# A third rank of experts on split matmuls, a new order of VectorE's work beside the experts, and the quad's units moved behind other experts

## The edit

Rank 2 joins the split ranks. The quad's four input units, loaded and used behind the four experts of rank 1 before, go behind experts 2 and 4 of rank 1 and 1 and 2 of rank 2; the quad's own step moves from before rank 2's first expert's to before its third's. All "in" pieces of the next expert are now rounded and subtracted behind the tanh (two of them stood ahead of it where the step before was split too), and the "out" pieces of the expert ahead of the quad's step go into the quad's step. VectorE's adds of the first two scatters go ahead of the pieces, those of the other two behind the first two pieces.

```diff
-SPLIT_RANKS = (0, 1)
+SPLIT_RANKS = (0, 1, 2)
...
+FOUR_BEHIND = ((1, 1), (1, 3), (2, 0), (2, 1))
...
-    ins, outs = [], []
-    for e in range(PER_GROUP):
-        u_in = add("in", 1, e, 0)
-        ins.append(add("in", 7, 0, e))
-        one(1, e, u_in, add("out", 1, e, 0))
-    for e in range(PER_GROUP):
-        u_in = add("in", 2, e, 0)
-        if e == 0:
-            four(7, ins, [add("out", 7, 0, part) for part in range(2)])
-        one(2, e, u_in, add("out", 2, e, 0))
-    return units, hidden
+    ins, outs, parts = [], [], {}
+    for rank in (1, 2):
+        for e in range(PER_GROUP):
+            u_in = add("in", rank, e, 0)
+            if (rank, e) == (2, 2):
+                four(7, ins, [add("out", 7, 0, part) for part in range(2)])
+            if (rank, e) in FOUR_BEHIND:
+                parts[len(hidden)] = len(ins)
+                ins.append(add("in", 7, 0, len(ins)))
+            one(rank, e, u_in, add("out", rank, e, 0))
+    return units, hidden, parts
...
-        FOUR_AT = FOUR - PER_GROUP
+        FOUR_AT = min(FOUR_PARTS)
...
         for x, n in enumerate(EXPERT_STARTS):
-            early = 2 if SPLIT_STEP[n - 1] else 0
-            BEFORE_TANH[n - 1] += [(x, "in", q) for q in range(early)]
-            AFTER_TANH[n - 1] = [(x, "in", q) for q in range(early, 4)] + AFTER_TANH[n - 1]
-            AFTER_TANH[n] += [(x, "out", q) for q in range(4)]
+            AFTER_TANH[n - 1] = [(x, "in", q) for q in range(4)] + AFTER_TANH[n - 1]
+            (BEFORE_TANH[FOUR] if n == FOUR - 1 else AFTER_TANH[n]).extend((x, "out", q) for q in range(4))
...
+                    for step in SCATTERS[n][:2]:
+                        add(*step)
                     if n < N_HIDDEN:
-                        for piece in AFTER_TANH[n]:
+                        for piece in AFTER_TANH[n][:2]:
+                            subtract_piece(piece)
+                    for step in SCATTERS[n][2:]:
+                        add(*step)
+                    if n < N_HIDDEN:
+                        for piece in AFTER_TANH[n][2:]:
                             subtract_piece(piece)
                     if n == N_HIDDEN and L < LAYERS - 1:
                         subtracts(L + 1, 0, 1)
-                    for step in SCATTERS[n]:
-                        add(*step)
...
-                    if FOUR_AT <= n < FOUR:
-                        four_part(n - FOUR_AT)
+                    if n in FOUR_PARTS:
+                        four_part(FOUR_PARTS[n])
```

More of the change, by code:

```diff
@@ L655, in build_program @@
         J_PT2 = [jobs.take(6 + i % 2)[0] for i in range(5)]
-        MOE_UNITS, HIDDEN = expert_order()
+        MOE_UNITS, HIDDEN, FOUR_PARTS = expert_order()
         N_UNITS, N_HIDDEN = len(MOE_UNITS), len(HIDDEN)
```

## The computation

```python
def grouped_moe(x, w_router, router_bias, w1, w3, w2):
    ...
    def expert_block(args):
        xb, e = args
        hid = jax.nn.silu(xb @ w1[e]) * (xb @ w3[e])     # 1024 -> 256 + 256
        return hid @ w2[e]                               # 256 -> 1024
    ...
    y = jnp.zeros((t, d), x.dtype).at[tok].add(ys[dest] * gate_sorted[:, None])
    return y.reshape(b, s_len, d)
```

## Baseline

| | before |
|---|---|
| median of 3 runs | 2334.89 us (2332.27 to 2334.97) |
| the profiled execution, its own time | 2338.21 us |
| its span | 2336.1 us |
| mean granted TensorE clock | 0.966 |
| TensorE busy (PE) | 2163.9 us, 93% of the span |
| VectorE busy (DVE) | 1081.3 us, 46% |
| ScalarE busy (ACT) | 696.5 us, 30% |

### Profiler output for the unedited kernel

One profiled execution on the slowest core, in us unless ns is written; L12 is line 12 of the kernel. 1 busy time (PEld: TensorE's weight loads), 2 busy tenths in 40 slices (PEclk: granted clock), 3 DMA queues, 4 the chain that ended last, 5 costly groups with the idle time before them and its releaser, 6 DMA issues.

```text
span 2336.1 us, 27478 instructions
## 1 busy us (share of the span) xinstructions
PE 2163.9 (93%) x11288; PEld 1630.4 (70%) x11288; DVE 1081.3 (46%) x1669; ACT 696.5 (30%) x1101; POOL 60.9 (3%) x98
## 2 busy tenths in 40 slices
PE   5999999999997889999999989998899999899987
PEld 3667778756686659979998754555499987545553
DVE  3333332526442236556645642354466466424543
ACT  3111222312211124443543311233235432112330
POOL 0000000100000000000000200000000002000000
PEclk9999999999997899999999989999999999899999
DMA  9555331222221135535433168889454331689892
GB/s 369 240 220 220 145 134 59 102 93 79 102 109 37 36 129 189 194 114 179 149 127 127 67 246 328 362 342 369 163 172 156 109 127 67 254 328 362 342 368 108
DMA packets 53884, 433.52 MB, mean 186 GB/s; under 512 B 7169, under 2 KB 8449, under 8 KB 17537
## 3 DMA queue, kind: packets, MB, share of 16 engines
q1 hardware_dynamic: 49904, 423.35, 47.0%
q10 hardware_dynamic: 3856, 8.42, 1.0%
HBM read 430.71 MB, written 1.05 MB: 185 GB/s over the span
## 4 chain that ended last, share of the span: by engine, by line
PE 57%; issue 35%; DVE 4%; DMA 1%; ACT 1%; DVEq 1%; POOL 0%; POOLq 0%; SPq 0%; ACTq 0%
PE bank L2725 25%; PE bank L2718 9%; PE bank L3428 5%; PE bank L3426 4%; PE bank L3483 3%; PE bank L3481 2%; PE bank L2662 1%; PE bank L3496 1%; PE bank L3352 1%; PE bank L2869 1%; PE bank L2827 1%; DVE ring_lo L2587 1%; DMA ring<-in_early 1%; DMA ring<-in_l_moe_in 1%; PE bank L3458 1%
## 5 line engine op out<-in xcount | busy, mean ns | idle before, releaser
L2725 PE MATMUL bank<-X_HI,ring_lo 128*128 128x256 f32 x1472 | 269.2, 284 | 2.1 <-issue 2.1
L2725 PE MATMUL bank<-HT_HI,W_HI 128*128 128x512 f32 (+1 forms) x704 | 240.2, 341 | 9.3 <-DVE ring_lo L1769 5.1
L2725 PE MATMUL bank<-HT_HI,ring_lo 128*128 128x512 f32 (+1 forms) x704 | 240.8, 342 | 0.0
L2725 PE MATMUL bank<-HT_LO,W_HI 128*128 128x512 f32 (+1 forms) x704 | 238.9, 339 | 0.0
L2725 PEld LDWEIGHTS bank<-X_HI,ring_lo 128*128 128x128 f32 x1472 | 229.5, 190 | 3.9 <-issue 3.8
L1135 ACT ACTIVATE W_HI<-ring 128x2048 fp32r<-128x2048 f32 x66 | 126.4, 1915 | 295.6 <-PE bank L2725 227.1
L2725 PE MATMUL bank<-HT_LO,ring_lo 128*128 128x256 f32 x736 | 208.1, 283 | 0.0
L1769 DVE TENSOR_TENSOR ring_lo<-ring,W_HI 128x2048 fp32r<-128x2048 f32 x66 | 151.1, 2289 | 55.3 <-ACT W_HI L1135 55.3
L2126 DVE TENSOR_TENSOR ring_lo<-ring,ring_lo 128x2048 fp32r<-128x2048 f32 (+2 forms) x64 | 143.3, 2247 | 44.1 <-ACT ring_lo L1329 43.0
L2725 PEld LDWEIGHTS bank<-HT_HI,W_HI 128*128 128x128 f32 x704 | 133.9, 190 | 36.7 <-issue 17.1
L2725 PEld LDWEIGHTS bank<-HT_HI,ring_lo 128*128 128x128 f32 x704 | 135.2, 192 | 14.7
(11 more groups left out here) (547 smaller groups left out, 3634.6 us busy)
## 6 DMA issues: line engine op xcount, KB each, us to landing
ring<-in_early SPq DMA_DIRECT2D x64, 2048.0 KB, 7.9
ring<-in_l_moe_in SPq DMA_DIRECT2D x38, 2048.0 KB, 13.3
ring<-in_l_dense SPq DMA_DIRECT2D x62, 1024.0 KB, 4.9
ring<-in_l_moe_out SPq DMA_DIRECT2D x12, 2048.0 KB, 13.5
slot<-in_l_moe_in SPq DMA_DIRECT2D x10, 2048.0 KB, 9.9
HT<-in_l_moe_in SPq DMA_DIRECT2D x8, 2048.0 KB, 10.7
slot_xg<-in_l_moe_in SPq DMA_DIRECT2D x8, 2048.0 KB, 11.4
ring<-in_l_moe_out SPq DMA_DIRECT2D x14, 1024.0 KB, 11.8
```

The lines of the kernel that those rows point to most:

```text
L2725: last = mm(out, a, b, start=start and n == 0, stop=stop and n == 2)
```

## Expected

The prediction took TensorE to set the time, nearly without gaps except two waits per layer for VectorE. It summed 16 + 12 + 3 - 4 = 27 us, so about 2308 us, 8 times in 10 between 2296 and 2322.

## Timing with the edit

The edit saved 1.0% of the run time.

| | before | after |
|---|---|---|
| median | 2334.93 us (2332.27 to 2335.80, 4 runs) | 2309.78 us (2308.62 to 2312.01, 4 runs) |
| ratio to before | 1 | 0.9895 (95% interval 0.9878 to 0.9912) |
| the profiled execution: its time, its span | 2338.21, 2336.1 us | 2308.62, 2306.8 us |
| TensorE, VectorE, ScalarE busy | 2163.9, 1081.3, 696.5 us | 2141.4, 1140.8, 744.6 us |
| mean granted TensorE clock | 0.966 | 0.971 |

The account below looks back on a forecast made before the run.

Parts of the forecast that it names:

- The split of rank 2 saves 16 us, and VectorE and ScalarE keep up: Rank 2's matmuls: each expert saves about 2.0 us of TensorE, four experts in two layers 16 us; feeding engines keep up.
- half busy: VectorE and ScalarE beside rank 1: only about half busy, so expected to manage rank 2's pieces with little to spare.
- the transfers 4 us: Unit transfers, at their limit in places: a faster TensorE asks earlier and later steps may wait; 4 us taken back.
- VectorE's order gives 12 us: Scatters' waits for VectorE: adds ahead of pieces remove most of a 5.37 us wait and lower clock; about 6 us a layer.
- The quad's step keeps its wait; 3 us: At the quad's step: its 3.43 us wait stays in kind, less 1 to 2 us a layer; 3 us in the sum.
- The strongest way to the other side: Rank 2's experts: pieces started behind the tanh come too late, 4 us wait each, lower clock; about 2345 us; slower 0.04.

## Afterwards

### Why the time came out as forecast, and the reasons did not

The main cause: the gain of 25 us comes from VectorE's order and from the steps' new places, and none of it, as far as these runs resolve, from the split of rank 2. With rank 2 left in float32 and the rest of the change in place, the kernel took 2308.27 us against 2309.78 for the whole change (ratios to before 0.9889 and 0.9895, intervals that overlap nearly whole). Moving VectorE's adds ahead of the pieces gave 12.6 us by itself (2324.31 us). The prediction's total, 27 us, was near by luck: its largest term, 16 us, was worth nothing, the quad's term of 3 us was worth about 14 with rank 2 in float32, and the two errors cancelled.

- **"The split of rank 2 saves 16 us, and VectorE and ScalarE keep up."** This is the step that failed. The saving on TensorE is real: half an up matmul takes 2.78 us split and 3.43 us in float32, in traces of the same steps, which with the down matmul is 8 us a layer. All of it is given back. In the first layer of the changed kernel TensorE waits 0.96, 1.81, 0.81 and 0.89 us for rank 2's pieces, and 3.33 us at the last step; the last down matmul then takes 4.63 us at the low clock, where the one behind the wait of 1.81 us took 3.03. That is 9.4 us; the float32 rank 2 has waits of 1.6 us in all in these places. The net, 7.8 us, is about what the matmuls save. The prediction read "half busy" off two short stretches, one beside rank 1 without an "out" piece in it, the other beside a float32 expert; in the changed kernel VectorE was busy 10.69 of 11.70 us beside rank 1 and 18.59 of 24 us in rank 2. More than the share of busy time it is the chain that counts: there is one set of high parts, so rounding starts only after the tanh of the expert before (or the last use of the set), and at a layer's last step no up matmul is left to hide it.
- **What ate it was that chain, together with late transfers.** With rank 2's matmuls split but nothing rounded or subtracted for it (stale high parts in place of both parts), the kernel took 2298.90 us, 10.9 less than the changed one and 9.4 less than with rank 2 in float32. The transfers have a part in two of the waits above: ahead of the 0.96 and the 0.89 us ScalarE was free and had waited 3.37 and 1.98 us for the unit, and the chain then added 2.46 us before TensorE could start. With nothing rounded, a transfer held TensorE itself for 2.28 us in the first layer, and half an up matmul behind it took 4.42 us in place of 2.78, most of it at the low clock. The prediction gave the transfers 4 us. No run brings the units earlier and keeps the pieces, so how the loss divides between chain and transfers stays open.
- **"VectorE's order gives 12 us."** Right. Alone it took the kernel before to 2324.31 us, 12.6 us less; with the adds back behind the pieces the changed kernel took 17 us more (2326.63 us). The Trainium skill says in "PSUM — Partial Sum Buffer", section Engine vs sequencer instructions, that the queues of ScalarE and VectorE are strict FIFO. The traces agree: an add that needed nothing but a scatter's result held the next scatter for 5.37 us, because pieces stood ahead of it in VectorE's program. The mechanism was not whole, though: with the order alone 1.91 us of the wait stayed, as the tanh behind which the adds stand waited for two pieces whose unit was 5.39 us late. In the changed kernel all pieces stand behind the tanh.
- **"The quad's step keeps its wait; 3 us."** Under-sized. With float32 in rank 2, the new places (and with them all "in" pieces behind the tanh) are worth the difference between 0.9948 and 0.9889, about 14 us. Two effects are read from the first layer's traces: rank 1's last down matmul has an up matmul of rank 2 ahead of it, so its wait of 3.43 us and the low clock behind it (with the order alone 5.49 us for a down matmul of 2.8) are gone but for a wait of 0.56, 5.5 us; and the rest of the adds' wait, with its clock, 3.5 us (1.91, and 1.55 more in the matmuls behind it). Together that is 9.0 us, and the first layer's stretch fell by 9.1 from the order alone to order and places. For the second effect the order about the tanh is enough: with the quad in its old places and the rest of the change kept, a unit of rank 1 was still 2.88 us late, and no scatter waited for an add. With rank 2 split the places are worth only some 6 us (2316.35 us with the old ones): the quad's step then waits 1.81 us for pieces in its old place and in its new one, so moving it removes less.
- **"The strongest way to the other side: pieces too late, 2345 us."** This mechanism was the one at work, at about 1 us for each expert rather than 4, with the new order and places, and the clock stayed at 1.00 behind those waits (from 1613 to 1650 us). With the split alone it was worse than feared: 2358.27 us, as the pieces of rank 2 also pushed VectorE's adds back (waits of 5.90 and 3.91 us at its scatters).

### What to carry to other kernels

Time saved on the busiest engine counts only as far as the engines that feed it have a chain that is shorter than what is left: before splitting one more stage, follow one item from its transfer through rounding, subtracting and the buffers that it must wait for, and look at the last item, which has nothing to hide behind. When several things change at once, undo each by itself; here the part with the largest forecast was worth nothing, and made the kernel slower by 1% without the others. In an engine that works in program order, put the short operation on which another engine waits ahead of long ones whose input may be late.

### What the runs showed of the hardware

TensorE's clock has two levels in these traces: matmuls of 512 columns follow each other after 0.23 us (granted clock 1.00, 2.4 GHz; the changed kernel from 1628.20 to 1631.20 us) or after 0.43 us (0.50, 1.2 GHz; the kernel before from 1590.20 to 1595.00 us). The Trainium skill states the same two in "TensorE: Matmul & The Clock Gate", Part 1. What was not expected is how close waits with and without the low clock lie: behind a wait of 1.81 us in the changed kernel the next down matmul ran at the full clock (3.03 us, against 2.8 with no wait ahead), while behind one of 1.91 us, with the adds moved ahead alone, the scatters took 1.89 us in place of 1.19 and half an up matmul 3.63 us in place of 2.78. A wait of that size cost 1.6 us more than its length in one case and 0.2 in the other. Nor does the low clock always begin where the wait ends: the wait of 3.33 us at the last step stands in both layers of the changed kernel, and in the first the first matmuls behind it are already at the low clock, while in the second the wait ends at 2284.88 us and the matmuls are at the low clock only from 2286.39 us on.
